# Attention's units in pairs, and the passage to the matrix memory on other banks with its first exponents ahead, in a two-layer hybrid backbone on eight cores

## The chip, the cores and the metric

One Trainium2 chip, 8 cores. Every core runs the same program on its own share of the batch: two prompt sequences of 256 tokens and one latent sequence of 1024, so 1536 tokens of width 1024, through two layers. No core waits for another. The metric is the device time in microseconds (us) of the slowest core, the median of several executions.

## The reference, cut to what matters

```python
def _layer(x, mod, pos, ctx, ...):
    h = _rmsnorm(x, norm1_g) * (1 + scale1) + shift1
    z = h @ w_in
    qa, ka, va, qm, km, vm, om, gm, fu, bg = jnp.split(z, ...)
    ...
    attn = _attend(qa, keys, vals)                 # 8 heads of 64, softmax over keys
    qk = jax.nn.silu(_short_conv(concat([qm, km]), conv_w))
    hm, st_f, st_b = _mlstm_bidir(qm, km, vm, gm, st_fw, st_bw)   # matrix memory, both directions
    hm = jax.nn.sigmoid(om) * _rmsnorm(hm, m_norm_g)
    fo = _fourier(fu)
    g_a, g_m, g_f = jnp.split(jax.nn.sigmoid(bg), 3, axis=-1)
    merged = g_a * (attn @ w_pa) + g_m * (hm @ w_pm) + g_f * (fo @ w_pf)
    x = x + gate1 * (merged @ w_out)
    h2 = _rmsnorm(x, norm2_g) * (1 + scale2) + shift2
    fg, fv = jnp.split(h2 @ w_ffn_in, 2, axis=-1)
    return x + gate2 * ((jax.nn.silu(fg) * fv) @ w_ffn_out)
```

The matrix memory's weights are exponents of gate sums, w = exp(dmat - mj), times the scores q.k of a chunk.

## The kernel before, in words

Each engine has a program of its own, and semaphores tie them. TensorE runs, for each layer, the q/k/v projection (`pe_qkv`), attention (`pe_attention`), the matrix memory (`pe_mcore`), the merge and the FFN.

**Attention** is 88 units (`UNITS`, NU = 88): eight items of one unit each for the prompt sequences (sweeps 0 and 1, four key heads) and eight items of ten units for the latents (sweeps 2 and 3). For a unit, `scores(u)` multiplies keys by queries with 64 rows of contraction in two row groups (L1178: 2 matmuls of 512 columns, or 4 of 256) into banks 0,1 (even u) or 2,3 (odd u); ScalarE's `exps(u)` writes exp of both banks into one of four PT buffers (L1599); `values(u)` multiplies PT by the values with 128 rows (L1192, 8 matmuls of 65 columns) into banks 4 and 5. `scores(u)` waits for `exps(u-2)` (a_ex), `values(u)` for `exps(u)`, `exps(u)` for `scores(u)`. After the last unit of an item VectorE's `finish` divides by the row sums (L1979, L1986, atok).

Beside each unit stand **sides**, pieces of other work laid out by `_attention_sides`, a planner with costs (COST, OWN) and times for which it takes a bank to be held (HOLD). All are 128-row work on banks 6 and 7: "ab" (L1144, first Fourier stage), "vo" (L1124, values and output gate of the memory), "fe", "fo", "fp" (L1152, L1160, Fourier), "cv" (L1132, convolution input), "gf" (L1101, Fourier gate), "pf" (L1116, Fourier projection), "at" (L1073, transposes of finished attention), "tr", "kt" (transposes), "slab" (L985, modulation; layer 0 only). "vo", "fe", "fo", "cv", "gf" are cut in two halves of four matmuls. The order of a unit is: scores(u+2), values(u), sides of u; in the first unit of an item the sides stand ahead of values(u). A side waits (s_free) until its bank has been read out. ScalarE reads out most kinds, in program order: `_attention_tasks` gives the side of unit u to slot u + LAG (LAG = 2), behind exps(u+2). VectorE reads out "pf", "fo" and "slab" at slot u + 1, and does the taps of "cv" after ScalarE. A silu of "cv" (ScalarE, then VectorE) stands 3 and 4 slots after its ScalarE slot.

The sides by unit in layer 0 (@ bank; a, b the halves), where the prediction speaks of them:

```text
0: ab0@6 vo0a@7 | 1: vo0b@7 | 2: ab1@6 vo1a@7 | 3: vo1b@7 | 4: ab2@6 vo2a@7 | 5: vo2b@7
6: at@6 ab3@7 vo3a@6 | 7: vo3b@6 | 8: at@7 slab@6 ab4@7 vo4a@6 | 9: vo4b@6 ab5@7
10: at@6 vo5a@7 | 11: vo5b@7 ab6@6 | 12: at@7 vo6a@6 | 13: vo6b@6 ab7@7
18: ab10@7 ab11@6 fe0a@7 | 19: fe0b@7 | 22: fo0@6 | 23: tr@7 vo10a@6
24: vo10b@6 | 25: tr@7 fe1@6 | 30: fp@7 cv00a@6 | 31: cv00b@6 | 32: fp@7 cv01a@7 | 33: cv01b@7
34: fp@6 cv02a@6 | 35: cv02b@6 | 46: cv12@7 | 47: slab@6 gf5a@6 | 48: gf5b@6 pf2@7 | 49: pf3@7 gf6a@6
52: at@6 at@6 gf7@7 | 53: slab@6 pf4@7 | 65: cv30@7 | 66: slab@6 gf13a@6 | 76: gf17b@6 | 77: pf14@7 pf15@6
80: gf19b@7 pf16@6 | 81: pf17@6 gf20a@7 | 84: kt@7 pf18@6 pf19@6 gf22a@7 | 86: kt@6 gf23@7 | 87: kt@6 pf20@7 pf21@7
```

`act_logf` (L1624 Abs, L1628 Exp, L1630 Ln, on the forget gates) is called at u = 0, 1, 2, and `act_decay` at u = 31. The first Tanh of the stage is that of vo0 (L1688), at slot 3.

**The passage.** Six sides are left for the end (`A_TAIL`): pf22, pf23, then the four transposes "at" of the last sweep, on banks 6 and 7 by turns. `pe_mcore` then waits for the last item's `finish` (a_nm) and for the last gate rows (g_as), and runs `exponents(0)` (L1234, L1239, L1243, banks 0 and 1), waits until the last two tail sides are read out, runs `scores(0)` (L1255, banks 2 and 3) and enters the steps. A step i of the memory is: exponents(i+1) (which wait for ScalarE's `weights(i)`, L1731 and L1732), the sides `ga` (L1101), the state update (L1269), scores(i+1), sides `pa` (L1116 with attnT, weights w_pa) and ga, values(i) (L1281, L1289), side pa. SyncE's `sp_mcore` waits until the last "at" is on its bank before it fetches wib (L718); POOL fetches w_pa (L786) into the slot that the last gf has left. `pool_mcore` waits for the last two tail sides to be read out.

## Time and profile before

| | us |
|---|---|
| median of 3 runs | 1818.62 (1817.13 to 1932.85) |
| the profiled execution: its time | 1822.17 |
| its span on the slowest core | 1820.6 |
| spans of the 8 cores | 1808.8 to 1820.6 |
| TensorE busy | 1671.0 (92%) |
| ScalarE busy | 734.5 (40%) |
| VectorE busy | 692.8 (38%) |

The span runs from the first to the last instruction of a core; the time has 1.6 us more around it. On the slowest core attention runs from 150.5 to 372 in layer 0 and from 1034.2 to 1239 in layer 1, and the steps of the memory begin at about 381 and 1247.5. PE is TensorE, PEld its weight loads, DVE VectorE, ACT ScalarE, POOL GpSimd, SP SyncE. A matmul's busy time in the rows includes a tail of some 0.17 us in which the next one already runs, so the distance of two starts, not the busy time, is what a group takes. The granted clock of TensorE is 1.00 at 2.4 GHz and 0.50 at 1.2 GHz; a stretch in between has had both.

### The profile page before, as it was taken

To read this page: it belongs to the slowest core of one execution; us is meant where nothing else is said; L and a number is where in the kernel's file an instruction comes from. 1 tells how busy PE (TensorE), PEld (TensorE's weight loads), DVE (VectorE), ACT (ScalarE), POOL (GpSimd) and SP (SyncE) were. 2 spreads that over 40 slices of the span, in tenths; PEclk is the share of its full clock that TensorE was granted. 3 is DMA by queue.
4 is the path that set the end of the run, shared out by engine and by line. 5 is a ranking of instruction groups with operands and counts; after the bars stand their busy time and mean duration, and the time that the engine had idled before them with its cause. 6 is when DMAs were issued, how large, how long until landed. Compare 5 with 4: busy or idle time off the path is not lost.

```text
span 1820.6 us, 29621 instructions; the slowest of 8 cores (1808.8 to 1820.6 us)
## 1 busy us (share of the span) xinstructions
PE 1671.0 (92%) x10584; PEld 785.1 (43%) x10584; DVE 692.8 (38%) x1121; ACT 734.5 (40%) x1176; POOL 414.3 (23%) x443
## 2 busy tenths in 40 slices
PE   5687888899899999999998798898999999999999
PEld 4243434344444444444443343344444434444454
DVE  2573742345535221121228465333553531221111
ACT  4557766633426311111335676663342631111111
POOL 1281100036561011111016500003656101100100
PEclk8698999989999999999999999998999999999999
DMA  9936595881566199888171414158146529351812
GB/s 225 139 137 95 66 145 91 142 225 37 62 175 71 22 118 133 104 98 75 47 153 24 69 28 60 47 116 214 43 60 178 67 26 102 49 61 17 94 52 58
DMA packets 196957, 169.59 MB, mean 93 GB/s; under 512 B 57984, under 2 KB 184320, under 8 KB 194256
## 3 DMA queue, kind: packets, MB, share of 16 engines
q0 software_dynamic: 153072, 95.59, 43.2%
q1 hardware_dynamic: 43744, 72.11, 12.7%
q8 instruction: 89, 1.46, 0.3%
q14 instruction: 52, 0.43, 0.1%
HBM read 229.08 MB, written 34.19 MB: 145 GB/s over the span
## 4 chain that ended last, share of the span: by engine, by line
PE 80%; DVE 5%; issue 5%; ACT 5%; POOL 3%; DMA 1%; another core or an unknown queue 0%; DVEq 0%; ACTq 0%; SPq 0%; POOLq 0%
PE bank L1413 25%; PE bank L1441 13%; PE bank L1101 9%; PE bank L1386 4%; PE bank L1355 4%; PE bank L1116 3%; PE bank L1178 3%; PE bank L1192 3%; PE bank L1132 3%; PE bank L1124 3%; PE bank L1347 1%; PE bank L979 1%; DMA xtmp<-xin 1%; PE bank L985 1%; PE bank L1152 1%
## 5 line engine op out<-in xcount | busy, mean ns | idle before, releaser
L1413 PE MATMUL bank<-hT,wb 128*128 128x512 bf16 x2112 | 462.2, 381 | 6.7 <-DVE hid L2278 6.7
L1413 PEld LDWEIGHTS bank<-hT,wb 128*128 128x128 bf16 x2112 | 206.6, 98 | 257.5 <-issue 13.8
L1441 PE MATMUL bank<-hid,f2w 128*128 128x512 bf16 x1056 | 235.4, 379 | 1.0 <-DVE modT L1877 1.0
L2278 DVE TENSOR_TENSOR hid<-bank,fsl 128x512 bf16<-128x512 f32 x132 | 91.1, 692 | 365.7 <-ACT fsl L1817 365.7
L1817 ACT ACTIVATE fsl<-bank 128x512 bf16<-128x512 f32 x132 | 78.7, 598 | 372.8 <-PE bank L1413 371.9
L1599 ACT ACTIVATE PT<-bank 128x1024 bf16<-128x1024 f32 x176 | 180.4, 1025 | 85.2 <-PE bank L1178 84.5
L1101 PE MATMUL bank<-hT,wb 128*128 128x512 bf16 x768 | 191.8, 388 | 19.2 <-DVE gfb L2020 5.5
L1441 PEld LDWEIGHTS bank<-hid,f2w 128*128 128x128 bf16 x1056 | 103.3, 98 | 120.5 <-issue 1.0
L1494 ACT ACTIVATE nsq<-xT 128x512 bf16<-128x512 f32 x96 | 59.3, 629 | 143.1 <-DVE xT L2289 90.7
L1101 PEld LDWEIGHTS bank<-hT,wb 128*128 128x128 bf16 x768 | 70.1, 99 | 101.1 <-issue 30.5
L2289 DVE SCALAR_TENSOR_TENSOR xT<-bank,modT,xT 128x512 f32<-128x512 f32 x48 | 36.0, 751 | 196.5 <-PE bank L1441 196.5
L795 POOL DMA_DIRECT2D wb<-w_f x44 | 38.7, 888 | 312.1 <-PE bank L1413 267.3
L1386 PE MATMUL bank<-merged,wb 128*128 128x512 bf16 x384 | 90.0, 379 | 3.2 <-DVE prm L2257 3.2
L1355 PE MATMUL bank<-hT,wb 128*128 128x512 bf16 x384 | 91.4, 384 | 0.0
L743 POOL DMA_DIRECT2D wb<-w_in x22 | 20.2, 924 | 289.7 <-PE bank L1441 98.0
L1132 PE MATMUL bank<-hT,wb 128*128 128x512 bf16 x288 | 73.6, 388 | 5.4 <-ACT foT L1720 5.4
L1178 PE MATMUL bank<-qT,kT 64*128 64x512 bf16 (+1 forms) x384 | 71.4, 386 | 7.3 <-ACT PT L1599 4.2
L1192 PEld LDWEIGHTS bank<-Vaug,PT 128*128 128x128 bf16 x1408 | 57.5, 100 | 43.8 <-issue 37.1
L1192 PE MATMUL bank<-Vaug,PT 128*128 128x65 bf16 x1408 | 75.5, 198 | 0.3 <-DVE atok L1986 0.3
L933 POOL TENSOR_TENSOR merged<-part,prm 128x512 bf16<-128x512 f32 x48 | 60.7, 1265 | 51.3 <-DVE prm L2257 50.1
L1903 DVE TENSOR_TENSOR ntmp<-xT,nrs 128x512 f32<-128x512 f32 x80 | 62.1, 796 | 19.9 <-ACT nrs L1509 16.6
L911 POOL TENSOR_TENSOR part<-part,gab 128x512 f32<-128x512 f32 x48 | 60.3, 1266 | 28.2 <-DVE gab L2020 28.2
(208 smaller groups left out, 2135.7 us busy)
## 6 DMA issues: line engine op xcount, KB each, us to landing
wb<-w_f POOLq DMA_DIRECT2D x44, 512.0 KB, 9.1
wb<-w_in POOLq DMA_DIRECT2D x20, 1024.0 KB, 13.7
wb<-w_ada POOLq DMA_DIRECT2D x20, 1024.0 KB, 15.3
xs<-xT SPq DMA_DIRECT2D x6, 2048.0 KB, 6.8
fsc<-gfb SPq DMA_DIRECT2D x48, 256.0 KB, 4.4
part<-fsc SPq DMA_DIRECT2D x8, 1536.0 KB, 11.6
xT<-xs SPq DMA_DIRECT2D x6, 2048.0 KB, 17.3
f2w<-w_f POOLq DMA_DIRECT2D x16, 704.0 KB, 16.7
```

What stands on the lines that cost most here:

```text
L1101: mm = pe.matmul(bank[:], lhsT=wv[:, k, (j % 4) * 128:(j % 4 + 1) * 128], rhs=self.hT[:, nt, k, :], start=(k == 0), stop=(k == 7))
L1132: mm = pe.matmul(bank[:], lhsT=wv[:, k, c * 128:(c + 1) * 128], rhs=self.hT[:, nt, k, :], start=(k == 0), stop=(k == 7))
L1178: mm = pe.matmul(banks[2 * (u % 2) + e][:, c * LB:(c + 1) * LB], lhsT=self.kT2[e * 64:e * 64 + 64, g, k0:k0 + 128], rhs=self.qT[e * 64:e * ...
L1192: mm = pe.matmul(banks[4 + e][:, lt * 65:(lt + 1) * 65], lhsT=self.PT[u % 4][:, e, c * LB + lt * 128:c * LB + (lt + 1) * 128], rhs=self.Va ...
L1355: mm = pe.matmul(bank[:], lhsT=gv[:, k, (j % 4) * 128:(j % 4 + 1) * 128], rhs=self.hT[:, nt, k, :], start=(k == 0), stop=(k == 7))
L1386: mm = pe.matmul(banks[g % 6][:], lhsT=wov[:, k, (j % 4) * 128:(j % 4 + 1) * 128], rhs=self.merged[:, PARTS.index((k, nt)), 0, :], start=( ...
L1413: mm = pe.matmul(banks[(2 * i + gv) % 6][:], lhsT=wv[:, k, c0:c0 + 128], rhs=self.hT[:, nt, k, :], start=(k == 0), stop=(k == 7))
L1441: mm = pe.matmul(banks[FBANK[g % 5]][:], lhsT=self.f2w[j][:, k, :], rhs=self.hid[:, k, nt * 512:(nt + 1) * 512], start=(k == 0), stop=(k = ...
L1599: act.activation(out=self.PT[u % 4][:].rearrange("p e x -> p (e x)"), in_=self.pairs[u % 2][:], func=AF.Exp, scale=0.125).then_inc(self.a_ ...
L1817: act.activation(out=self.fsl[i % 2][:], in_=self.banks[(2 * i) % 6][:], func=AF.Silu).then_inc(self.h_sl, 1)
L1903: dve.tensor_tensor(out=self.scaled(ni, o, k)[:], in0=self.xc(k, block_of(ni, o)), in1=self.nrs_of(ni, o)[:], op=ALU.mult).then_inc(self.n ...
L2278: dve.tensor_tensor(out=self.hid[:, j, nt * 512:(nt + 1) * 512], in0=self.banks[(2 * i + 1) % 6][:], in1=self.fsl[i % 2][:], op=ALU.mult). ...
```

## The change

Attention's loop goes by pairs of units: scores(p+2) and scores(p+3) together, then for both units of the pair values and sides in the old order; the sides of unit 0 stand ahead of the first pair. ScalarE's slot for a side becomes (u | 1) + 2, so that both sides of a pair are read out after exps(p+3); silu goes one slot later; `act_logf` goes to u = 1, 3, 5. The tail's transposes go to banks 4 and 5 and two of them stand first; the order is at0, at1, exponents(0) (which now wait for the last exps), scores(0), pf22, pf23, at2, at3. ScalarE runs weights(0) between the two pairs of transposes. Waits follow the banks.

```diff
 SIDES = []
-ON_BANK = {0: 0, 1: 0, 6: 0, 7: 0}
+ON_BANK = {0: 0, 1: 0, 4: 0, 5: 0, 6: 0, 7: 0}
 LAG = 2
...
                 h += 1
-    tail, b = [], bank()
-    for k, args in [("pf", (n,)) for n in (NPART - 2, NPART - 1)] + [("at", (3, lt)) for lt in range(4)]:
-        tail.append(_side(l, k, args, b))
-        b = 13 - b
+    b = bank()
+    tail = [_side(l, "at", (3, lt), 4 + lt % 2) for lt in range(4)]
+    tail += [_side(l, "pf", (NPART - 2 + n,), (b, 13 - b)[n]) for n in range(2)]
     return out, tail
...
                 continue
-            a = u + LAG
+            a = (u | 1) + LAG
             if it.kind == "slab":
...
                 for p in ([0], [], [1, 2])[nt]:
-                    put(act, a + 3, ("silu", c, p))
-                    put(dve, a + 4, ("silu", c, p))
+                    put(act, a + 4, ("silu", c, p))
+                    put(dve, a + 5, ("silu", c, p))
     return act, dve
...
-        self.s_full, self.s_free = {b: sem("s_full%d" % b) for b in (0, 1, 6, 7)}, {b: sem("s_free%d" % b) for b in (0, 1, 6, 7)}
+        self.s_full, self.s_free = {b: sem("s_full%d" % b) for b in ON_BANK}, {b: sem("s_free%d" % b) for b in ON_BANK}
...
-        last = A_TAIL[l][-1]
+        last = A_TAIL[l][3]
         sp.wait_ge(self.s_full[last.bank], last.n + 1)
...
     def pool_mcore(self, pool, l):
-        for last in A_TAIL[l][-2:]:
-            pool.wait_ge(self.s_free[last.bank], last.n + 1)
+        for g in range(3):
+            kt = the(l, "kt", g)
+            pool.wait_ge(self.s_free[kt.bank], kt.n + 1)
         pool.wait_ge(self.d_fs[0], 16 * (NPART // 6) * (l + 1))
...
             n, b, m = NS * l + i, i % 2, IN0[i]
+            if i == 1:
+                last = A_TAIL[l][3]
+                pool.wait_ge(self.s_full[last.bank], last.n + 1)
             if st["state_in"]:
...
             c, p = it.args[0], 0 if it.kind == "fe" else 4
+            if c == 0 and half in (0, None):
+                self.pe_channels(pe, l, range(4 + p, 8 + p))
             if (it.kind, c) == ("fe", 0) and half in (0, None):
...
                 pe.wait_ge(self.d_dft, 16)
+                self.pe_channels(pe, l, range(4))
             for n in range(4):
...
             mm.then_inc(self.s_full[it.bank], 1)
+    def pe_channels(self, pe, l, tiles):
+        for t in tiles:
+            ab = the(l, "ab", t)
+            pe.wait_ge(self.s_free[ab.bank], ab.n + 1)
...
         pe.wait_ge(self.d_vc, 32 * (l + 1))
+        def sides(u):
+            for it, half in A_SIDE[l][u]:
+                self.pe_side(pe, l, it, half)
         scores(0)
         scores(1)
-        for u in range(NU):
-            if u + 2 < NU:
-                scores(u + 2)
-            if UNITS[u][1] == 0:
-                for it, half in A_SIDE[l][u]:
-                    self.pe_side(pe, l, it, half)
-            values(u)
-            if UNITS[u][1] != 0:
-                for it, half in A_SIDE[l][u]:
-                    self.pe_side(pe, l, it, half)
-        for it in A_TAIL[l]:
-            self.pe_side(pe, l, it, None)
+        sides(0)
+        for p in range(0, NU, 2):
+            if p + 2 < NU:
+                scores(p + 2)
+                scores(p + 3)
+            for u in (p, p + 1):
+                first = UNITS[u][1] == 0
+                if first and u > 0:
+                    sides(u)
+                values(u)
+                if not first:
+                    sides(u)
...
                 pe.wait_ge(self.k_en, n)
+            else:
+                for last in at[2:]:
+                    pe.wait_ge(self.s_free[last.bank], last.n + 1)
             for d, t in enumerate(st["tiles"]):
...
-        pe.wait_ge(self.a_nm, len(AITEMS) * (l + 1))
+        at, pf = A_TAIL[l][:4], A_TAIL[l][4:]
+        for it in at[:2]:
+            self.pe_side(pe, l, it, None)
+        pe.wait_ge(self.a_ex, NU * (l + 1))
         pe.wait_ge(self.g_as, l + 1)
         exponents(0)
-        for last in A_TAIL[l][-2:]:
+        scores(0)
+        for it in pf + at[2:]:
+            self.pe_side(pe, l, it, None)
+        for last in pf:
             pe.wait_ge(self.s_free[last.bank], last.n + 1)
...
         pe.wait_ge(self.vm_one, l + 1)
-        scores(0)
         for i in range(NS):
...
                 exps(u)
-            if u < 3:
-                self.act_logf(act, l, u)
+            if u in (1, 3, 5):
+                self.act_logf(act, l, u // 2)
             if u == W_AT:
...
                 self.act_side(act, l, *what)
-        for it in A_TAIL[l]:
-            if it.kind != "pf":
-                self.act_side(act, l, it.kind, it)
     def act_logf(self, act, l, step):
...
+        at = A_TAIL[l][:4]
+        for it in at[:2]:
+            self.act_side(act, l, "at", it)
         weights(0)
+        for it in at[2:]:
+            self.act_side(act, l, "at", it)
         for i in range(NS):
...
                 finish(UNITS[u][0])
-        for it in A_TAIL[l]:
-            if it.kind == "pf":
-                self.dve_side(dve, l, "pf", it)
+        for it in A_TAIL[l][4:]:
+            self.dve_side(dve, l, "pf", it)
         if l == 0:
```

## Rows read from the trace of the kernel before

**Rows 1.** The page's engines: busy us, share, instructions.

```profile
PE 1671.0 (92%) x10584; PEld 785.1 (43%) x10584; DVE 692.8 (38%) x1121; ACT 734.5 (40%) x1176; POOL 414.3 (23%) x443
```

**Rows 2.** The timeline of one unit, late in attention (start us, busy us).

```profile
306.45 1.03 PE L1132 MATMUL bank<-hT,wb 128*128 128x512 bf16 x4
...
307.31 1.03 PE L1101 MATMUL bank<-hT,wb 128*128 128x512 bf16 x4
...
308.27 0.39 PE L1178 MATMUL bank<-qT,kT 64*128 64x512 bf16 x2
...
308.59 0.42 PE L1192 MATMUL bank<-Vaug,PT 128*128 128x65 bf16 x8
```

**Rows 3.** TensorE in attention, layer 0, by line (busy us, mean ns, idle).

```profile
L1178 PE MATMUL bank<-qT,kT 64*128 64x512 bf16 (+1 forms) x192 | 36.1, 391 | 3.6 <-ACT PT L1599 2.1 <-ACT kT L1559 1.5
```

**Rows 4.** The timeline where layer 1's attention starts.

```profile
1034.24 1.04 PE L1178 MATMUL bank<-qT,kT 64*128 64x256 bf16 x8 [1.53 <-ACT kT L1559]
...
1036.23 1.02 ACT L1599 ACTIVATE PT<-bank 128x1024 bf16<-128x1024 f32 x1
...
1037.40 0.61 PE L1178 MATMUL bank<-qT,kT 64*128 64x256 bf16 x4 [2.12 <-ACT PT L1599]
...
1041.85 1.57 ACT L1630 ACTIVATE t<-t,pv 64x1536 f32<-64x1536 f32 x1
...
1045.08 1.28 ACT L1688 ACT_TABLE_LOAD   x1
1046.38 0.39 ACT L1688 ACTIVATE thv<-bank 128x256 f32<-128x256 f32 x1
...
1046.91 1.76 PE L1124 MATMUL bank<-wb,hT 128*128 128x512 bf16 x4 [2.50 <-ACT thv L1688]
...
1054.67 0.39 PE L1178 MATMUL bank<-qT,kT 64*128 64x512 bf16 x2
```

**Rows 5.** ScalarE's table loads by line, whole span.

```profile
L1774 ACT ACT_TABLE_LOAD x2 | 2.6, 1283 | 6.5 <-DVE ms L2231 6.5
L1788 ACT ACT_TABLE_LOAD x2 | 2.6, 1283 | 0.0
```

**Rows 6.** The timeline of unit 8 of layer 1.

```profile
1059.60 0.39 PE L1178 MATMUL bank<-qT,kT 64*128 64x512 bf16 x2
...
1060.14 1.03 ACT L1599 ACTIVATE PT<-bank 128x1024 bf16<-128x1024 f32 x1
...
1061.07 0.58 ACT L1661 COPY attnT<-bank 128x512 bf16<-128x512 bf16 x1
...
1061.79 1.02 PE L1124 MATMUL bank<-wb,hT 128*128 128x512 bf16 x4 [1.08 <-ACT attnT L1661]
```

**Rows 7.** Two waits of 2.6 us of TensorE in attention, from the timeline.

```profile
270.67 1.02 PE L1101 MATMUL bank<-hT,wb 128*128 128x512 bf16 x4 [2.63 <-DVE modT L1877]
...
321.24 1.86 PE L1101 MATMUL bank<-hT,wb 128*128 128x512 bf16 x4 [2.59 <-DVE modT L1877]
```

**Rows 8.** The timeline of layer 0's passage.

```profile
372.13 1.02 PE L1116 MATMUL bank<-foT,wpf 128*128 128x512 bf16 x4 [0.94 <-DVE gfb L2020]
...
377.06 0.38 PE L1234 MATMUL bank<-maskb,identb 128*128 128x512 bf16 x1
...
380.74 0.58 PE L1234 MATMUL bank<-maskb,identb 128*128 128x512 bf16 x1 [0.91 <-ACT W L1732]
...
388.15 1.08 PE L1116 MATMUL bank<-attnT,wb 128*128 128x512 bf16 x4
```

**Rows 9.** When w_pa is fetched in layer 0, and its DMA (KB, us to landing).

```profile
370.25 0.75 POOL L786 DMA_DIRECT2D wb<-w_pa  x1 [16.56 <-PE bank L1101]
...
wb<-w_pa POOLq DMA_DIRECT2D x1, 1024.0 KB, 14.3
```

**Rows 10.** Windows over the passage: busy by engine, then PEclk, DMA, GB/s.

```profile
375.00:385.00 10.00, 8.17 (x52) 4.32 (x53) 1.50 (x5) 4.28 (x8) 1.19 (x2) 0.65 1.05 227
385.00:395.00 10.00, 10.00 (x67) 4.65 (x66) 4.93 (x10) 2.58 (x5) 5.25 (x7) 0.84 0.90 226
```

## The prediction

> **What bounds the kernel now.** I read the page's engines first: TensorE is busy for 92% of the span, no other engine for over 40% [rows 1]. So a cut of TensorE's own time counts nearly in full, and another engine matters where TensorE waits for it. By line, attention's 192 matmuls of scores take 36.1 us of TensorE's record in layer 0, with 3.6 us of waits before them, both at the start of the stage [rows 3]. The timeline of one unit shows a cost that no wait shows: four matmuls of 512 columns start 0.86 us after the four before them (306.45 to 307.31), so one takes 0.215; from those four to the first score it is 0.96 (307.31 to 308.27), 0.10 more; and from the scores to the values it is 0.32 (308.27 to 308.59), where the two scores, side by side in two row groups, stream for 0.215, again 0.10 more [rows 2]. Each block of scores among 128-row work thus costs 0.20 us beyond its columns. Then I read the waits of the stage: at its start the first exps and the functions beside them hold TensorE (2.12 and 2.50 us) [rows 4], and where a bank is used twice in a unit TensorE waits for ScalarE's read-out (1.08) [rows 6]. Last the passage: TensorE is at pf21 at 372.13 and begins the second exponents at 380.74 [rows 8], with the granted clock at 0.65 and then 0.84 [rows 10].
>
> **Pairs: what they save.** After scores(0) and scores(1), 86 blocks of scores per layer stood alone and now stand as 43 double blocks. That the inside of a double block is free shows at the start: 8 matmuls of 256 columns, two at a time at the low clock, 4 x 0.215 plus the tail of 0.17, make 1.03, and the row has 1.04 [rows 4]. So 43 x 0.20 = 8.6 us per layer, 17.2 in all, if nothing else moved.
>
> **Pairs: what they cost.** Both sides of a pair are now read out behind two exps. In unit 8 the exp starts 0.54 after the scores, the read-out 0.93 after that (at 1.47), and TensorE goes on at 2.19 [rows 6]. With two exps the read-out starts at 1.47 + 0.93 = 2.40, and TensorE goes on at 3.12. The pair had a second score block of 0.215 + 0.20 after that point, which now lies inside the wait. So such a pair changes by 0.93 - 0.42 = +0.5 us, where a plain one changes by -0.20. Waiting instructions on ScalarE hold up the next exps, but these have the other unit's work to hide in. By the plan of sides, six pairs per layer have an even unit whose ScalarE read-out is needed again within the pair at once: 6, 8, 24, 32, 34, 52. 6 x 0.5 = +3.0. Seven more (22, 46, 48, 62, 76, 80, 84) lose in part: there the odd unit's scores used to fill a wait for VectorE, or the read-out is late by a part of 0.93. These I put between -0.2 and +0.5 and take +0.2: 7 x 0.2 = +1.4. The other 30 pairs earn 30 x 0.20 = -6.0. In a few of them the moved scores or a later silu fill a wait better than before (10 to 16, 18, 30, 66, 68, 78); between 0 and -4 per layer, taken -2.0.
>
> **The start.** Before: exp(0) at 1036.23, then Abs at once, exp(1), Exp, exp(2), Ln at 1041.85, and the table load for Tanh at 1045.08 [rows 4]. TensorE sat still for 2.12 us for exp(0), which ab0 and vo0a now fill. But the first Tanh stays at slot 3, and the Ln moves from slot 2 to slot 5, behind it. The set that Tanh needs lacks Ln: further down a Ln after a Tanh has its load (L1774, twice) and the next Tanh too (L1788, twice) [rows 5]. So Ln at slot 5 needs a load and the Tanh of vo1 another; against that the first Tanh needs none if the first load brings Exp and Tanh together. One or two loads more per layer, then, at 1.30 each (1045.08 to 1046.38) [rows 4], on an engine that is the bound there. By hand, with one more: exps 0 and 1 to 1038.1, Abs to 1039.5, exps 2 and 3 to 1041.3, Exp to 1042.7, ab0 and vo0 to 1043.8, exps 4 and 5 to 1045.6, load and Ln to 1048.4, ab1, vo1 with its load to 1050.8. TensorE gets bank 7 for vo2 at about 1051.0 and has vo2, values(4) and values(5) behind it: 2 x 0.87 + 0.5 at the high clock, 3.9 at the low. The scores of 8 then start at 1053.4 to 1055.0, where they started at 1054.67 [rows 4]. I take -0.5 per layer; a second load makes it +0.8, and the bounds are -2 and +2.5.
>
> The Trainium skill ("ScalarE activation tables: per-element evaluation and per-set limits", "Table sets in the compiler and the runtime") says that loads are placed for the greedy longest run; by that the first set is the one with Exp and Tanh and there is one load more. The Trainium skill ("ScalarE: Activation LUTs", "What ACT_TABLE_LOAD costs") adds a drain of about 1380 ns to the 1283 of a load, so 2.66 us a switch, which speaks against this change; the sum would be 2.8 us worse over two layers. The row disagrees: the next instruction starts 1.30 us after the load [rows 4].
>
> So attention, per layer: -6.0 + 3.0 + 1.4 - 2.0 - 0.5 = -4.1, both layers -8.2. On top I put +2 for the low clock. TensorE now stands still for some 2 us in the six pairs (from about 1.2 to 3.12 after the scores). After waits of 2.6 the next four matmuls took 1.02 once (high clock) and 1.86 once (low) [rows 7].
>
> **The passage.** Up to pf21 (372.13) nothing changes. Then the transposes at0, at1 need no read-out of banks 6 and 7, exponents(0) start at about 373.4 in place of 377.06, and take 1.75 at the high clock; scores(0) 0.3, pf22, pf23 0.9, at2, at3 0.8 bring TensorE to 377.2. It waits for VectorE to read pf23 to 377.8; ScalarE's weights(0) have ended by 376.6. Exponents(1) start at 377.8, not at 380.74 [rows 8]: 2.9 us earlier. With 1.75 for them, ga0 1.7 and 0.6 for update and scores, TensorE stands at pa0 at 381.9, where it was at 388.15 [rows 8]: 6.3 us. But pa0 needs w_pa, fetched at 370.25 when gf23 leaves the slot, and landing 14.3 us later, at 384.55 [rows 9]; the fetch moves with gf23 and not with the tail. What is left is 388.15 - 384.55 = 3.6 us: w_pa is late next. SyncE's wib still waits for at3 (377.2, as before), and feeds only step 1 (values(1)), behind pa0, so it costs nothing more. POOL's new waits (kt, at3) are over before its work comes. Were the clock never down here, the two windows would give 10 x 0.35 + 10 x 0.16 = 5.1 us of full speed back [rows 10], most of which is inside the 6.3. But the new wait of 2.7 us may bring the low clock again; a spell costs between 0 and 5.1, I take 2.4, at one time in two: 1.2. So -2.4 per layer, -4.8 in both (layer 1 has the same instructions). The bounds are 0 and -6.3 per layer.
>
> **Edits at nothing.** pe_channels' waits (Fourier pieces for their inputs) are for read-outs that ScalarE did at least a unit before; bare, each would cost the read-out's 0.7 us, three times per layer. values(0) of the memory waits for at2 and at3, 2 us after they ran. exponents(0) waits for the last exps, 3 us old.
>
> **Sum.** -8.2 + 2 - 4.8 = -11. Against the profiled execution: 1822.2 - 11 = 1811.2 (its span 1820.6 becomes 1809.6). The median of the runs lies 3.6 below that execution, so I predict 1808.
>
> **Rivals.**
> 1. Slower than before: the low clock. In the six pairs per layer TensorE is still for 1.9 us, in the passage for 2.7. If the clock falls at most of those in attention, say 9 of 12, each costs 2.4: 21.6 in place of the 2, so -11 - 2 + 21.6 = +8.6, 1827 on the median's scale. It decides from 6 spells (14.4 us) on. For it: the 1.86 of one of two rows [rows 7], and that the passage fell to 0.65 with no wait over 1 us [rows 8, 10]. Against: the other row, and that much of units 6 to 17 is paced by ScalarE.
> 2. The pairs pay in full. ScalarE is busy for 40% [rows 1]; if the two exps never stand in the way and the clock holds: -17.2 - 1 in attention and -7.2 in the passage, -25.4, so 1793. Against: the 1.08 us wait behind one exp [rows 6] becomes one behind two by program order.
> 3. The passage gives nothing: the low clock after w_pa, or a landing 3 us later under the same transfers. -6.2, so 1812.
> 4. The change does not do what it says: the 0.20 is not of the change between 64 and 128 rows but of any group's start, and the double block pays it inside. Then a same-bank pair costs 0.7, one of the seven 0.4, a plain one nothing: 6 x 0.7 + 7 x 0.4 - 2.5 = +4.5 per layer, the sum 9 + 2 - 4.8 = +6.2, and 1825. Against: the 1.04 of rows 4, and 0.86 between two 128-row groups [rows 2].
>
> **How the numbers follow.** The forecast 0.50 (its own range 1800 to 1817), rival 1 0.17, rival 2 0.15, rival 3 0.13, rival 4 0.05. The range reaches into rivals 1 and 2: 1793 to 1828. Over 2% (about what a measurement of this kernel can tell from no change) would be below 1782 or above 1855: beyond the sum of every bound on the fast side, and more than all twelve spells on the slow one. Faster 0.02, same 0.96, slower 0.02.
>
> **What would show it.** Per layer 43 double score blocks with no gap inside; 3 table loads in attention (4: the second load); in pairs 6, 8, 34 and 52 waits of TensorE for ScalarE of about 2 us; sc(8) of layer 1 about 20 us after the first scores; exponents(1) some 2.9 us earlier after pf21 and then pa0 waiting for w_pa's DMA. Wrong if attention is not shorter by 3 to 6 us a layer, if there is no wait at pa0, or if the granted clock is lower than before over attention.

## The result and the profile after

The changed kernel takes 1832.14 us (median of 4, 1830.14 to 1835.35) beside 1818.4 for the kernel before on the same chip: a ratio of 1.0072 (95% interval 1.006 to 1.0084). It is slower by 0.7%. I had forecast 1808, and my range ended at 1828: the sign was wrong. Its profiled execution took 1832.13 (span 1830.3). Some executions of either kernel are several per cent longer, with the cores of one die at a lower granted clock; the ratios here leave these out. TensorE does less work and waits more; the page's engines, against [rows 1]:

```profile
PE 1659.4 (91%) x10584; PEld 782.8 (43%) x10584; DVE 691.1 (38%) x1121; ACT 726.9 (40%) x1178; POOL 414.7 (23%) x443
```

**The blocks pair as meant.** The timeline late in layer 1's attention (start, busy), against [rows 2]:

```profile
1146.07 1.02 PE L1135 MATMUL bank<-hT,wb 128*128 128x512 bf16 x4
1147.03 0.60 PE L1189 MATMUL bank<-qT,kT 64*128 64x512 bf16 x4
1147.57 0.42 PE L1203 MATMUL bank<-Vaug,PT 128*128 128x65 bf16 x8
```

Before the block 0.96, as for the single one; inside it 0.54 for two scores, twice 0.215 and 0.11 once. A pair with no wait in it is 0.21 shorter than before.

**The wait behind two exps**, pairs 6 and 8 of layer 1, against [rows 6]:

```profile
1060.14 0.61 PE L1189 MATMUL bank<-qT,kT 64*128 64x512 bf16 x4
...
1060.69 1.94 ACT L1621 ACTIVATE PT<-bank 128x1024 bf16<-128x1024 f32 x2
...
1062.52 0.59 ACT L1679 COPY attnT<-bank 128x512 bf16<-128x512 bf16 x1
...
1063.25 1.86 PE L1127 MATMUL bank<-wb,hT 128*128 128x512 bf16 x4 [1.96 <-ACT attnT L1679]
...
1067.18 0.61 PE L1189 MATMUL bank<-qT,kT 64*128 64x512 bf16 x4
...
1069.55 0.59 ACT L1679 COPY attnT<-bank 128x512 bf16<-128x512 bf16 x1
...
1070.29 1.02 PE L1127 MATMUL bank<-wb,hT 128*128 128x512 bf16 x4 [1.96 <-ACT attnT L1679]
```

In pair 8 the read-out starts 2.37 us after the scores and TensorE goes on at 3.11; the forecast had 2.40 and 3.12. But the same wait of 1.96 stands in pair 6, and there the next four matmuls take 1.86 and not 1.02: half the clock. The windows from scores(8) to scores(86) of both layers, with the granted clock (the number ahead of the last two), of before and then of after:

```profile
170.84:361.37 190.53, 168.61 (x1593) 78.27 (x1592) 89.21 (x141) 123.49 (x177) 14.08 (x16) 0.96 0.71 105
1054.67:1228.23 173.56, 154.58 (x1274) 68.20 (x1272) 87.58 (x131) 122.90 (x177) 4.96 (x6) 0.99 0.30 59
```

```profile
169.40:366.66 197.26, 166.97 (x1593) 79.19 (x1590) 88.85 (x141) 119.43 (x176) 14.34 (x16) 0.92 0.63 102
1060.14:1240.93 180.79, 152.83 (x1274) 68.98 (x1272) 87.18 (x131) 119.23 (x176) 4.96 (x6) 0.95 0.28 57
```

In layer 1 the time in which TensorE does nothing went from 173.56 - 154.58 = 19.0 to 180.79 - 152.83 = 28.0 us, and the clock from 0.99 to 0.95. TensorE's waits in layer 0's attention (us in total, times, longest), of after:

```profile
PE bank L1104 <- DVE modT L1900: 4.2, 2, 3.1
PE bank L1135 <- ACT foT L1738: 4.0, 2, 2.3
PE bank L1166 <- ACT foT L1738: 3.0, 1, 3.0
PE bank L1157 <- ACT ABt L1719: 2.7, 1, 2.7
PE bank L1076 <- ACT attnT L1679: 2.3, 1, 2.3
```

**The start**, against [rows 4], and ScalarE's table loads of the stage by line:

```profile
1039.25 1.03 PE L1189 MATMUL bank<-qT,kT 64*128 64x256 bf16 x8 [1.53 <-ACT kT L1581]
1039.94 1.28 ACT L1621 ACT_TABLE_LOAD   x1 [1.05 <-PE bank L1189]
...
1048.51 0.37 ACT L1706 ACTIVATE thv<-bank 128x256 f32<-128x256 f32 x1
...
1050.72 1.28 ACT L1648 ACT_TABLE_LOAD   x1
...
1052.02 1.58 ACT L1648 ACTIVATE t<-t,pv 64x1536 f32<-64x1536 f32 x1
...
1054.35 1.28 ACT L1706 ACT_TABLE_LOAD   x1
...
1056.17 1.71 PE L1127 MATMUL bank<-wb,hT 128*128 128x512 bf16 x4 [1.59 <-ACT thv L1706]
...
1060.14 0.61 PE L1189 MATMUL bank<-qT,kT 64*128 64x512 bf16 x4
```

```profile
L1621 ACT ACT_TABLE_LOAD x2 | 2.6, 1283 | 2.1 <-PE bank L1189 2.1
L1648 ACT ACT_TABLE_LOAD x2 | 2.6, 1283 | 0.0
L1706 ACT ACT_TABLE_LOAD x2 | 2.6, 1283 | 0.0
```

Three loads per layer where there were two: the first serves Exp and Tanh (the Tanh at 1048.51 has no load ahead of it), then one for Ln, one for Tanh. Scores(8) stand 20.9 us after the first scores, 20.4 before.

**The passage** of layer 0, against [rows 8 to 10] (SPq and POOL are the queues that issue DMAs):

```profile
377.71 0.59 PE L1119 MATMUL bank<-foT,wpf 128*128 128x512 bf16 x2 [0.94 <-DVE gfb L2042]
...
378.58 0.38 PE L1248 MATMUL bank<-maskb,identb 128*128 128x512 bf16 x1
...
382.99 0.38 PE L1248 MATMUL bank<-maskb,identb 128*128 128x512 bf16 x1 [0.98 <-DVE gfb L2042]
383.07 5.44 SPq L717 DMA_DIRECT2D wib<-wsc  x8
...
389.62 1.02 PE L1119 MATMUL bank<-attnT,wb 128*128 128x512 bf16 x4 [2.44 <-DMA wb<-w_pa]
390.48 3.34 PE L1104 MATMUL bank<-hT,wb 128*128 128x512 bf16 x8
...
391.62 0.93 DVE L2185 TENSOR_TENSOR Ctmp<-Cst,wib 128x260 f32<-128x260 f32 x1 [4.23 <-DMA wib<-wsc]
...
394.98 0.38 PE L1248 MATMUL bank<-maskb,identb 128*128 128x512 bf16 x1
```

```profile
375.00:385.00 10.00, 7.88 (x80) 4.63 (x78) 4.92 (x10) 4.97 (x10) 1.95 (x3) 1.00 0.95 232
385.00:395.00 10.00, 7.56 (x49) 3.36 (x47) 3.51 (x7) 2.46 (x5) 3.40 (x5) 0.83 0.91 223
```

After pf21 exponents(1) come at 5.3 us, not 8.6, pa0 at 11.9, not 16.0, and waits for w_pa; the eight matmuls behind it take 3.34 us at the low clock. Exponents(2) stand at 17.3, not 19.8. VectorE stands 4.23 us for wib, a wait that it did not have before.

### The profile page after: what moved, and what is told of

Its sections match the earlier page's. It is cut to its first block, busy times and chain, and to the rows that moved or that the text cites. A ratio compares the mean times of both kernels' runs of the same rounds, so it can differ in the third digit from the quotient of the medians.

```text
span 1830.3 us, 29653 instructions; the slowest of 8 cores (1820.2 to 1830.3 us)
## 1 busy us (share of the span) xinstructions
PE 1659.4 (91%) x10584; PEld 782.8 (43%) x10584; DVE 691.1 (38%) x1121; ACT 726.9 (40%) x1178; POOL 414.7 (23%) x443
## 4 chain that ended last, share of the span: by engine, by line
PE 75%; ACT 6%; issue 5%; DVE 5%; DMA 4%; POOL 3%; another core or an unknown queue 0%; DVEq 0%; ACTq 0%; SPq 0%; POOLq 0%
PE bank L1435 25%; PE bank L1463 12%; PE bank L1104 8%; PE bank L1408 4%; PE bank L1377 4%; PE bank L1119 3%; PE bank L1127 2%; PE bank L1135 2%; PE bank L1189 2%; PE bank L1203 2%; ACT PT L1621 2%; DMA xtmp<-xin 2%; DMA wb<-w_pa 1%; DMA wb<-w_ada 1%; PE bank L1369 1%
## 5 line engine op out<-in xcount | busy, mean ns | idle before, releaser
L1621 ACT ACTIVATE PT<-bank 128x1024 bf16<-128x1024 f32 x176 | 170.7, 1025 | 38.9 <-PE bank L1189 38.9
L1203 PEld LDWEIGHTS bank<-Vaug,PT 128*128 128x128 bf16 x1408 | 63.6, 102 | 56.9 <-issue 39.2
L742 POOL DMA_DIRECT2D wb<-w_in x22 | 20.4, 936 | 296.9 <-PE bank L1463 98.0
L1127 PE MATMUL bank<-wb,hT 128*128 128x512 bf16 x192 | 60.4, 446 | 10.7 <-ACT attnT L1679 5.9
L1926 DVE TENSOR_TENSOR ntmp<-xT,nrs 128x512 f32<-128x512 f32 x80 | 62.1, 796 | 19.8 <-ACT nrs L1531 16.6
## 6 DMA issues: line engine op xcount, KB each, us to landing
wb<-w_in POOLq DMA_DIRECT2D x20, 1024.0 KB, 12.8
wb<-w_ada POOLq DMA_DIRECT2D x20, 1024.0 KB, 15.4
part<-fsc SPq DMA_DIRECT2D x8, 1536.0 KB, 11.1
```

Source lines behind the costliest of these rows:

```text
L1127: mm = pe.matmul(bank[:], lhsT=self.hc(k, t), rhs=wv[:, k, :], start=(k == 0), stop=(k == 7))
L1203: mm = pe.matmul(banks[4 + e][:, lt * 65:(lt + 1) * 65], lhsT=self.PT[u % 4][:, e, c * LB + lt * 128:c * LB + (lt + 1) * 128], rhs=self.Va ...
L1621: act.activation(out=self.PT[u % 4][:].rearrange("p e x -> p (e x)"), in_=self.pairs[u % 2][:], func=AF.Exp, scale=0.125).then_inc(self.a_ ...
L1926: dve.tensor_tensor(out=self.scaled(ni, o, k)[:], in0=self.xc(k, block_of(ni, o)), in1=self.nrs_of(ni, o)[:], op=ALU.mult).then_inc(self.n ...
```

## The experiments

The table gives stretches of each profiled execution as differences from the kernel before. Each stretch is cut in pieces ("units" at scores(10), (20), (36), (54) and (68)), and the medians over the 8 cores of its pieces are added; taken whole, the median of a stretch differs from this by up to 1.3 us. The columns: "start" is scores(0) to scores(8), "units" scores(8) to scores(86), "passage" pf20 to the first matmul of the merge, each for layer 0 / layer 1. "Lost" is what the clock took of "units": its length times one minus the granted clock (part of that falls into waits and costs nothing).

| kernel | ratio to before (95%) | start | units | lost (before 6.0 / 0.9) | passage |
|---|---|---|---|---|---|
| changed kernel | 1.0072 (1.006 to 1.0084) | +0.4 / +0.5 | +6.7 / +8.0 | 11.1 / 8.5 | -1.9 / -2.7 |
| att_only | 1.0067 (1.0041 to 1.0093) | +0.3 / +0.3 | +4.9 / +8.6 | 9.4 / 8.5 | -1.6 / -1.2 |
| pass_only | 1.0046 (1.0005 to 1.0086) | +0.1 / -0.1 | +2.0 / +1.2 | 6.8 / 1.7 | -2.5 / -3.5 |
| lag_unit | 0.9948 (0.9896 to 1.0) | +0.2 / +0.3 | -4.8 / -4.2 | 8.6 / 1.7 | -1.2 / -2.7 |
| wpa_early | 1.0082 (1.005 to 1.0115) | +0.2 / +0.5 | +7.2 / +9.1 | 11.1 / 8.5 | -0.7 / -1.3 |
| filler | 1.003 (1.0007 to 1.0053) | 0.0 / +0.5 | +2.5 / +4.8 | 7.0 / 3.4 | -2.1 / -2.3 |
| lag_logf | 0.9937 (0.9923 to 0.9952) | -0.2 / +0.1 | -3.6 / -4.2 | 8.5 / 1.7 | -2.4 / -3.1 |
| at_first | 1.008 (1.0063 to 1.0097) | 0.0 / +0.6 | +8.5 / +8.1 | 14.5 / 8.5 | -3.4 / -3.8 |
| combo | 0.9962 (0.9948 to 0.9977) | -0.2 / 0.0 | -3.8 / -4.2 | 8.5 / 1.7 | +0.1 / -0.7 |
| wib_first | 0.9919 (0.9899 to 0.9938) | -0.2 / +0.1 | -3.8 / -4.3 | 8.5 / 1.7 | -3.4 / -4.5 |
| wib_exp | 0.9929 (0.9912 to 0.9946) | -0.2 / 0.0 | -3.8 / -4.4 | 8.5 / 1.7 | -4.5 / -3.4 |
| wib_wpa | 0.9954 (0.9937 to 0.9971) | -0.1 / +0.1 | -3.7 / -2.8 | 8.5 / 3.4 | -0.2 / -1.0 |
| lag_fill | 0.9931 (0.9895 to 0.9968) | -0.2 / +0.1 | -7.4 / -4.2 | 4.3 / 1.7 | -2.2 / -2.7 |

### The two parts alone

att_only has attention's part with the old tail and passage; pass_only has the new tail and passage with the old loop, the old slots and the old act_logf.

```diff
 # att_only
-    tail = [_side(l, "at", (3, lt), 4 + lt % 2) for lt in range(4)]
...
+    for k, args in [("pf", (n,)) for n in (NPART - 2, NPART - 1)] + [("at", (3, lt)) for lt in range(4)]:
...
-        for it in pf + at[2:]:
-            self.pe_side(pe, l, it, None)
 # pass_only
-            a = (u | 1) + LAG
+            a = u + LAG
...
-        for p in range(0, NU, 2):
+        for u in range(NU):
```

> Attention's part of the change alone (pairs, the read-outs' slot (u|1)+2, silu, the forget gates' functions at 1, 3, 5); the passage as before. Theory A: in the changed kernel the stretch from the first scores to pf20 is longer by 7.2 us (layer 0) and 8.8 us (layer 1), the passage and the memory's steps shorter by 1.9 and 2.7; the two parts add up, so this kernel takes 1818.4 + 16.0 = 1834 us (1832 to 1837). Rival: the two parts work on each other (attention's later end moves the passage's DMAs), then it is over 3 us off that.

> The passage's part alone (transposes on banks 4 and 5, first exponents and scores ahead of pf22 and pf23), attention's loop as before. Theory A: 1818.4 - 4.6 = 1814 us (1811 to 1816), with a wait for w_pa's DMA of about 2.5 us in each layer and the low clock behind it. Rival: without the pairs ahead of it the passage gives its full 3.6 us per layer, 1811 or less; or nothing, 1818.

The loss is attention's: att_only has it without the passage, +5.2 and +8.9 us in start and units. The passage gains 2.5 and 3.5 us alone. The time of pass_only doesn't show that, and the forecast of 1814 us was missed: its interval lies just above 1, while its profiled spans (1806.7 to 1821.6) lie where those of before do (1808.8 to 1820.6); its units, the same code as before, took 2.0 and 1.2 more, nearly all between scores(20) and scores(36). The granted clock tells why in layer 0: cores 0 and 1 ran from 169 to 207 and from 211 to 235 us at 0.81, a level that no other core had there. Over the six others the units of layer 0 take 188.4 us, beside 188.7 before. Most of its other executions have one or two pairs of neighbouring cores with a low mean clock too. Without such pairs (both cores at a mean clock of 0.963 or less), the median span of a core is 1811.8 us, beside 1813.5 before, so the passage alone gives some 2 us and not 6. What takes back the rest isn't settled.

### The slots of the read-outs

```diff
-            a = (u | 1) + LAG
+            a = u + LAG
...
-                    put(act, a + 4, ("silu", c, p))
-                    put(dve, a + 5, ("silu", c, p))
+                    put(act, a + 3, ("silu", c, p))
+                    put(dve, a + 4, ("silu", c, p))
```

> The changed kernel with the read-out slot of before, u + 2, and silu 3 and 4 slots behind: ScalarE reads the even unit's sides out between the two exps. Theory A (the read-outs behind two exps make TensorE wait for 2 to 3 us in pairs 6, 18, 34, 40, 44, 52, and the clock falls at these): attention's stretch is shorter than before the change by 6 to 10 us per layer, and the time 1800 us (1795 to 1809). Theory B (the extra table load and the changed start cost it): nothing moves after pair 10, and the time stays within 4 us of 1832.

With double blocks kept and only the slots old, the units go from +6.7 / +8.0 to -4.8 / -4.2: 23.7 us in both layers, and the time lost to the clock from 19.6 to 10.3. Theory A was right in kind and too high in size: start and units are 4.6 and 3.9 us shorter than before, not 6 to 10. (The ratio is wide: in its profile too, two cores, at a clock of 0.81 for some 160 us, took 1824 us and the other six 1800 to 1805.) The same slots with the old act_logf (lag_logf, below), pair 8 of layer 1:

```profile
1053.73 0.60 PE L1189 MATMUL bank<-qT,kT 64*128 64x512 bf16 x4
...
1054.28 1.02 ACT L1621 ACTIVATE PT<-bank 128x1024 bf16<-128x1024 f32 x1 [0.23 <-PE bank L1189]
...
1055.20 0.58 ACT L1679 COPY attnT<-bank 128x512 bf16<-128x512 bf16 x1
...
1055.92 1.02 PE L1127 MATMUL bank<-wb,hT 128*128 128x512 bf16 x4 [1.04 <-ACT attnT L1679]
```

One exp, the read-out, then the other exp: TensorE goes on 2.19 after the scores, exactly as before [rows 6], and the pair is 0.43 shorter than before where the changed kernel's is 0.49 longer.

### The clock behind a wait

Are the 23.7 us waits, or waits and clock? The filler gives TensorE matmuls whose result nobody reads while it waits.

```diff
+FILL = {(0, "fp", 0, 1): 21, (1, "fp", 0, 1): 21, (0, "cv", 0, 2): 16, (1, "cv", 0, 2): 16,
+        (0, "at", 2, 1): 16, (1, "at", 2, 1): 16}
...
+            for k in range(FILL.get((l, it.kind) + it.args, 0)):
+                pe.matmul(self.banks[4][:, 260:512], lhsT=self.bd[:, 0:128], rhs=self.bd[:, 0:252], start=False, stop=False,
+                          skip_group_check=True)
```

> The changed kernel with matmuls nobody reads (252 columns each into columns 260 to 511 of bank 4, which hold nothing) in front of three waits per layer: 21 ahead of fp (0,1) in pair 30, 16 ahead of cv (0,2) in pair 34, 16 ahead of at (2,1) in pair 52. At 2.4 GHz they take 2.2, 1.7 and 1.7 us and so lie inside the waits of 3.0, 2.3 and 2.3 us that TensorE has there anyway. The work of the reference is unchanged. Theory A (the waits are half of the loss, and the other half is the granted clock that falls behind each wait of some 2 us): the clock stays at 1.00 behind the three pairs. From scores(8) to scores(86) the changed kernel loses 11.1 us (layer 0) and 8.5 us (layer 1) to the low clock; each of the three spells is worth 1.7 to 3.4, so attention becomes 5 to 8 us shorter per layer, some 12 in both, and the time 1820 (1816 to 1826) on the scale of 1832. Rival B (the low clock comes from elsewhere, or the matmuls behind a wait are slow for another reason): the fill costs nothing and gives nothing, within 2 us of 1832, or it is slower by what sticks out of the waits.

Pair 52 of layer 1, of the changed kernel and then of filler:

```profile
1168.75 0.61 PE L1189 MATMUL bank<-qT,kT 64*128 64x512 bf16 x4
...
1172.27 0.48 PE L1076 MATMUL bank<-identb,atok 128*128 128x128 bf16 x4 [2.34 <-ACT attnT L1679]
1172.55 3.51 PE L1104 MATMUL bank<-hT,wb 128*128 128x512 bf16 x8
```

```profile
1164.41 0.60 PE L1195 MATMUL bank<-qT,kT 64*128 64x512 bf16 x4
...
1165.42 1.88 PE L1067 MATMUL bank<-bd 128*128 128x252 bf16 x16
1167.93 0.38 PE L1082 MATMUL bank<-identb,atok 128*128 128x128 bf16 x4 [0.62 <-ACT attnT L1685]
1168.15 1.89 PE L1110 MATMUL bank<-hT,wb 128*128 128x512 bf16 x8
```

The transposes start 3.52 us after the scores in both: the wait is the same. But the eight matmuls behind it take 3.51 in one and 1.89 in the other. Against before, pairs 34 and 52 of layer 1 are 1.72 and 2.15 longer in the changed kernel and 0.48 and 0.48 in filler; 0.5 is what the forecast priced for the wait alone. In the three filled pairs the granted clock is 1.00 on all eight cores in both layers; in the changed kernel it fell there on six to eight of the eight. In all, units are 7.3 us shorter in both layers, lost time falls by 9.2, and the ratio is 1.003, not 1.0072. Theory A holds in kind; it had said 12 us, and three places per layer gave 7.3.

lag_fill is the same with the old slots, on two waits that the kernel before has as well (18 matmuls ahead of fp (0,1), 16 ahead of gf (13) of layer 0).

> lag_logf (ratio 0.9937) with matmuls nobody reads inside two of the long waits that the kernel before has too: 18 of 252 columns ahead of fp (0,1) in pair 30 (a wait of 2.7 us in both layers) and 16 ahead of gf (13) in pair 66 of layer 0 (2.4 us). Theory A: the clock no longer falls behind them; from scores(8) to scores(86) lag_logf loses 8.5 us (layer 0) and 1.7 us (layer 1) to the low clock, of which three spells go, 1.7 us each: 3 to 5 us less, a ratio of 0.991 to 0.992. Rival B: nothing, 0.9937, or slower by what sticks out of the waits.

Layer 0 answers (lost 8.5 to 4.3, units -3.6 to -7.4), layer 1 does not (units -4.2 both times: a stretch at the low clock went at pair 30 and another came behind scores(59)), and the ratio's interval holds both answers.

### The logarithm of the gates

```diff
-            if u in (1, 3, 5):
-                self.act_logf(act, l, u // 2)
+            if u < 3:
+                self.act_logf(act, l, u)
```

> The changed kernel with the old read-out slots (u + 2, silu 3 and 4 slots on) and the gates' logarithm at slots 0, 1, 2 as before, so with two table loads per layer in attention and not three. lag_unit, with the old slots alone, has scores(6) to scores(8) 3.9 us longer than before in both layers and scores(2) to scores(6) 3.6 to 3.8 shorter. Theory A: the third load (1.30 us) and the Ln behind the first Tanh stand in front of the read-out that vo2 and vo3 wait for, so scores(0) to scores(8) get 1.3 to 2.5 us shorter per layer, 3 to 5 in both: a ratio to the kernel before of 0.9925 (0.991 to 0.994) where lag_unit had 0.9948. Rival B: with the logarithm ahead, the exps of units 2 and 3 stand behind it as they did before, TensorE waits for them instead, and the start stays within 1 us of lag_unit's: ratio 0.9948.

Rival B was nearer: one load fewer and the start only 0.4 and 0.3 us shorter than in lag_unit. The two ways to place the logarithm cost nearly the same. lag_logf is the change without its slots and its act_logf, and is faster than both kernels.

### w_pa and wib

wpa_early fetches w_pa ahead of the second half of the gate weights, into the slot that is free earlier.

```diff
-        seq += [..., (("wpa", l), s[0]), (("wg", l, "a", 1), s[3])]
+        seq += [..., (("wpa", l), s[3]), (("wg", l, "a", 1), s[0])]
```

> The changed kernel with w_pa and the second half of the attention gate's weights in each other's buffer and order, so that w_pa is fetched some 17 us earlier. Theory A (w_pa's landing holds pa0, and the clock falls during that wait): both waits for it (2.44 and 2.50 us) and the low clock behind them go, 3.5 to 4.5 us per layer, 1824 us (1822 to 1827). Rival: wib's transfer, landing at the same time, holds the steps all the same, and no more than 2 us go in all.

The wait at pa0 is gone (exponents(1) to pa0 3.1 and 2.8 us shorter than before, 1.5 and 1.1 in the changed kernel), and the passage as a whole is worse: the time came back behind pa0 (a ratio of 1.0082 where some 8 us less than 1832 were forecast). This told me that something else was late there. at_first moves at2 and at3, for which wib waits:

```diff
         exponents(0)
+        for it in at[2:]:
+            self.pe_side(pe, l, it, None)
         scores(0)
-        for it in pf + at[2:]:
+        for it in pf:
             self.pe_side(pe, l, it, None)
```

> The changed kernel with the transposes at2 and at3 directly behind exponents(0), ahead of scores(0), pf22 and pf23. SyncE's fetch of wib waits for at3, so it starts 1.2 us earlier. Theory W (wib is late: VectorE stands for it in its decay of the state and the read-outs behind that stand too, and TensorE waits for these ahead of exponents(2) and of the ga behind them, 0.67 and 1.34 us): from pa0 to the merge the stage loses 1 to 2 us per layer of what it gained, while exponents(1) come 0.6 to 0.8 later because pf23 is now last and its read-out uncovered. In all 1 us less per layer, 1830 (1828 to 1832) where the changed kernel has 1832. Rival V (wib is not what VectorE's late read-outs wait for): no shorter from pa0 to the merge, and 1.5 us longer in all, 1833.5.

wib's fetch did not start earlier, because on SyncE's queue it stands behind the stores of pf22 and pf23. It started 0.65 us later behind pf21. But the decay that needs wib came 6.9 and 6.5 us after the first issue, not 8.2 and 7.9 (medians), and VectorE's wait fell from 3.8 and 3.6 us to 2.6 and 2.7; why it landed sooner is open. The passage was 1.5 and 1.1 us shorter, and the time 1834.5: its units, code that this edit does not touch, lost 3.4 us more to the clock in layer 0. Most of that comes from cores 6 and 7, at a clock of 0.81 for about half of this stretch; over the other six the median is 12.1, beside 11.1. combo adds both to lag_logf and sets exponents(1) ahead of the wait for pf23's read-out.

```diff
+        exponents(1)
         for last in pf:
             pe.wait_ge(self.s_free[last.bank], last.n + 1)
...
-            if i + 1 < NS:
+            if 0 < i < NS - 1:
                 exponents(i + 1)
```

> All that the theories say together: the changed kernel with the old read-out slots, the logarithm at slots 0, 1, 2, the transposes at2 and at3 ahead of scores(0), exponents(1) ahead of the wait for pf23's read-out, and w_pa fetched ahead of the second half of the gate weights, into the slot that is free first. Theories A and W: attention as in lag_logf (8 to 12 us shorter than before in both layers), the passage 5 to 7 us per layer shorter than before, since neither w_pa nor wib nor pf23 is late: 20 to 24 us below the kernel before, a ratio of 0.988 (0.986 to 0.990). Rival: the clock falls in the passage or a transfer is still late: no better than lag_logf, 0.992 to 0.995.

A miss: pa0 to exponents(2) is 4.6 and 4.1 us longer than before, and the passage gains nothing. TensorE comes early and stands for VectorE, which stands 6.5 us for wib. So wib itself was brought forward on SyncE's queue:

```diff
-            for n in range(NPART):
+            for n in range(NPART - 2):
...
+            if m == 0:
+                for n in (NPART - 2, NPART - 1):
+                    it = the(l, "pf", n)
+                    sp.wait_ge(self.s_free[it.bank], it.n + 1)
+                    sp.dma_start(out=self.fsc[:, n, :], in_=self.gfb[n % 6][:]).then_inc(self.d_fs[n % 6], 16)
```

> lag_logf (ratio 0.9937) with the transposes at2 and at3 directly behind exponents(0) and, on SyncE's queue, the first fetch of wib ahead of the stores of pf22 and pf23. In at_first wib's fetch still stood behind those stores, so it began where it had begun, at exponents(1). Theory W: now it begins some 3 us ahead of exponents(1), VectorE's wait of 4.3 us for it falls to about 1, the waits of TensorE ahead of exponents(2) and of the ga behind them (1.1 and 1.3 us, with what the low clock adds) go, and from pa0 to the merge the stage falls by 1.5 to 3 us per layer against lag_logf; exponents(1) come 0.7 later because pf23's read-out has no cover. In all -1 to -4 us, a ratio of 0.992 to 0.993. Rival V (something else holds VectorE and TensorE there, w_pa's transfer above all): pa0 waits longer for w_pa's DMA, whose traffic wib now meets, and the ratio stays at 0.9937 or goes up.

> wib_first with exponents(1) ahead of the wait for the read-outs of pf22 and pf23, which only the ga behind needs. TensorE waits there for 1.7 us in wib_first, and exponents(1) take 1.7. Theory: exponents(1) start 1.7 us earlier, weights(1) with them, and only w_pa's landing is left to wait for at pa0; so pa0 does not move much (within 0.5 us) but exponents(2) do by up to 1: 0 to -2 us against wib_first in both layers. Rival: the wait at pa0 grows past 2 us and the granted clock falls behind it, so nothing is gained or up to 2 us are lost.

> wib_exp with w_pa fetched ahead of the second half of the gate weights, into the slot that is free 18 us earlier. combo had w_pa early and wib late, and lost 4.6 and 4.1 us between pa0 and exponents(2), where VectorE stood 6.5 us for wib. Theory W: with both early, pa0 follows exponents(1) after 4.1 us and exponents(2) follow pa0 after about 4 (lag_logf: 5.6 and 5.0), so the passage is 2 to 4 us per layer shorter than in lag_logf and the whole 1802 to 1805 where lag_logf has 1808, a ratio of 0.990 to 0.992. Rival: wib's landing follows at3 by some 10 us whatever is ahead of it on the queue, and the wait only changes its place again: no shorter than lag_logf, 0.9937 or more.

VectorE's wait for wib in layer 0's passage, core 3, of lag_logf, wib_first and wib_wpa in turn:

```profile
DVE Ctmp L2185 <- DMA wib<-wsc: 3.7, 1, 3.7
```

```profile
DVE Ctmp L2192 <- DMA wib<-wsc: 2.2, 1, 2.2
```

```profile
DVE Ctmp L2193 <- DMA wib<-wsc: 5.1, 1, 5.1
```

wib_first's times came out as theory W said: pa0 to exponents(2) at +0.2 / 0.0 beside before (lag_logf +1.0 / +1.0), the passage 1.0 and 1.4 us shorter, and 1804.83 us, the best of the study (ratio 0.9919; lag_logf 0.9937, the intervals overlap). VectorE's wait fell to 2.2 us, not to about 1. That it was the place on SyncE's queue isn't shown: the edit holds that of at_first too, which alone had brought pa0 to exponents(2) to +0.1 / +0.7 and the passage to -3.4 / -3.8. Beside that the queue gave nothing in layer 0 and 0.7 us in layer 1. wib_exp gained nothing that can be told (0.9929). wib_wpa went as its rival said: wib lands 10.5 us after its first issue (370.55 to 381.07), and 8.1 in wib_exp (367.19 to 375.30), so the wait only changes its place. What is in flight when wib is issued is the gate weights' second half in the one and w_pa in the other, 1024 KB each and issued 5.2 us ahead of wib in both; why the one delays it more was not tried and stays open.

## Why the prediction was wrong

**What held.** The 0.20 us per block (a plain pair: -0.21), the price of a read-out behind two exps (2.37 and 3.11 beside 2.40 and 3.12; +0.49 in pairs 8 and 32 of layer 1 beside +0.5), three table loads per layer, exponents(1) 3.3 us earlier after pf21 (2.9 forecast), a wait for w_pa (2.44 beside 2.7 on the slowest core; medians over the cores of 1.5 and 1.7), and the passage as a sum: -1.9 and -2.7 per layer, -2.4 forecast.

**The step that failed** is the one on the low clock: "On top I put +2 for the low clock." In the units the clock took 6.8 us before and 19.6 after, 12.8 more. The six pairs that I had priced at +3.0 per layer came to +8.2 and +7.5; filler shows that such a pair costs 0.48 when the clock stays up. The 2 us came from a coin toss over two waits [rows 7], counted once for the stage and not once for each of twelve pairs. Rival 1 was this mechanism, put at 0.17, decided from 6 spells (stretches at a clock of 0.50) on. There are 8 more (medians of 3.5 before and 11.5 after); on average 6 per core begin in the twelve priced pairs, where there was none, and most of the other new ones at pairs 18 and 40. It had said 1827.

**The second step** is "The other 30 pairs earn 30 x 0.20 = -6.0. In a few of them ... taken -2.0." That was -8.0 per layer. Three of the 30 lie in the start, whose -0.5 was counted beside them, so 0.6 of it stood twice. Outside the six and the seven, 27 pairs that could be compared gave -2.7 and -0.2. Pair 18 was on the list of those that gain: it lost 1.5 and 2.5 (0.9 to 1.0 on the cores where the clock stayed up), its wait for ab's read-out on the bank that fe0 takes growing from 1.24 to 2.6. Pairs 40, 44 and 72, not on any list, lost 0.6 to 2.2 each. In pair 40 of layer 1 gf (2) waits 1.27 for VectorE's taps of cv; with the slots of lag_unit pairs 40, 44 and 72 cost -0.4 to +0.4, so it was the later slots, not the pairs. I had followed the slot of a side to its bank, and not on to what VectorE does behind it.

**The start** was +0.4 and +0.5 where -0.5 was taken, within its bounds. By the rule of greedy longest runs in the Trainium skill ("ScalarE activation tables: per-element evaluation and per-set limits", "Table sets in the compiler and the runtime") the first load would serve Exp and Tanh, and the trace agrees: no load ahead of the first Tanh. A drain of 1380 ns beside the load, as the Trainium skill has it ("ScalarE: Activation LUTs", "What ACT_TABLE_LOAD costs"), doesn't show: 1050.72 to 1052.02 is 1.30 us again.

**The passage** came out by two errors against each other. To pa0 it gained 4.9 and 5.0 us, where 3.6 was forecast ahead of the clock's 1.2: w_pa landed 12.7 and 12.8 us after its issue (medians), and the forecast had taken the 14.3 of one core. Behind pa0 it lost 3.0 and 2.3 again, where the text says that wib "costs nothing more". wib is needed by VectorE's decay, which stands ahead of VectorE's read-outs of pa and ga, and these free the banks for exponents(2) and the ga behind. How much of the 3.0 and 2.3 is wib's stays open: with its wait down to 2.4 and 1.7 us (medians) wib_first still loses 1.4 and 0.7 there.

Together: the forecast had attention at -8.2 + 2 and the passage at -4.8; measured are start and units at +15.5 and the passage at -4.6. So of the 24 us between 1808 and 1832, 22 are attention's: some 11 the clock, some 11 waits that the later slots made and that I had not followed. The split is by the granted clock and by filler, and is good to a few us, since part of the low clock falls into waits.

## What to carry to other kernels

Price a wait of TensorE twice: its length, and the low clock on the work behind it, for every place at once; here a pair with a wait of some 2 us cost 0.5 by itself and 1.7 to 2.2 with the clock. When work is moved in pairs, try the read-outs where they were: double blocks with the old slots took 9 us off the units, with the later slots they put 15 on. When a transfer is the next to be late, look at every engine's queue for what waits for it, also at an engine that reads it only once. And look at the granted clock of each core before a difference is put down to the edit.

## What the runs showed of the hardware

- After like waits of TensorE the granted clock fell to 0.50 (1.2 GHz) at one place and not at another: a wait of 1.96 us was followed by 1.86 us for four matmuls in pair 6 and by 1.02 in pair 8. Busy work inside the wait, even with 0.6 to 0.8 us of it left, kept 1.00 (2.4 GHz) in pairs 30, 34 and 52.
- The spells differ between cores that run the same code in one execution: in the units of layer 0 of the changed kernel four cores lost 8.5 us to the clock and four 13.7 to 15.4.
- Two neighbouring cores can stand at a granted clock of 0.81 for some 130 to 160 us while the six others don't: cores 0 and 1 in pass_only, 2 and 3 in lag_unit, 6 and 7 in at_first.
- wib's fetch, small pieces issued over some 5 to 7 us, took 8.1 us from its first issue to its landing in wib_exp and 10.5 in wib_wpa (core 3, layer 0), though the weights in flight beside it had the same size.
